# A mixture-of-experts kernel: results scattered by token row, a fifth slot for expert weights, and a mixer's products in another order

## What was changed

Four things change.

- Results are scattered by token. `y_rows` in DRAM shrinks to 1024 rows of 4 KB, seen as 2048 of 2 KB, one for each pair of token and choice. A table `dest` gives, for each of the 48 possible windows and each of 128 partitions, the half row that it belongs to, or a number out of range where the slot isn't the expert's own. It is made by inverting the positions with a one-hot matmul. The stores (and the tail's, now on GpSimd) are indirect DMAs with a bounds check, and rows out of range are left out.
- The fetch needs no gather any more: SP loads whole tiles.
- A fifth slot of the ring lies in `xn` (gate and up) and in a new buffer `last_down`. It is filled with expert 4 once the sorted rows are stored; the loop loads from expert 5 on.
- In `hgrn` the eight state products of a chunk come first, then the eight with the values, one bank after the other. The zero fill of spare rows goes.

```diff
@@ -26,12 +26,13 @@
-RING = 4
+RING = 5
+IN_RING = 4
 TAILS = 1 + SLOTS // WIN
+TILES = E - 1 + TAILS
+Y_TOP = 2 * T
...
-        self.y_rows = nc.dram_tensor("moe_y_rows", (WIN * (E + TAILS - 1), D), F32, kind="Internal").ap()
+        self.y_rows = nc.dram_tensor("moe_y_rows", (2 * Y_TOP, D // 2), F32, kind="Internal").ap()
...
@@ -205 (constants) @@
-            nc.vector.memset(b.ring[:, RING_END - ZEROS:RING_END], 0.0)
@@ -412 (even_project, sync) @@
-            spill = b.y_rows[WIN * E:WIN * (E + TAILS - 1), :].rearrange("(p q r) n -> q p (r n)", p=P, r=ZEROS // D)
-            for q in range(spill.shape[0]):
-                sp.dma_start(spill[q], b.ring[:, RING_END - ZEROS:RING_END]).then_inc(zeroed, 16)
...
@@ -616 (even_project, vector) @@
-            dve.wait_ge(zeroed, 16 * (WIN * (TAILS - 1) * D // (P * ZEROS)))
@@ -1208,13 +1203,13 @@
                 for i in range(4):
                     for g in range(2):
                         nc.tensor.matmul(b.bank[4 + g][:, 64 * i:64 * i + 64], QE[64 * g:64 * g + 64, i, P * c:P * c + P],
-                                         S[64 * g:64 * g + 64, i, :], start=True, stop=False)
-                    for g in range(2):
+                                         S[64 * g:64 * g + 64, i, :], start=(i == 0), stop=False, skip_group_check=True)
+                for g in range(2):
+                    for i in range(4):
                         h = 2 * i + g
                         last = nc.tensor.matmul(b.bank[4 + g][:, 64 * i:64 * i + 64], AT[:, c % 2, 4 * g + i, :],
-                                                m.I[:, c, 64 * h:64 * h + 64], start=False, stop=True)
-                        if i == 3:
-                            last.then_inc(o_made, 1)
+                                                m.I[:, c, 64 * h:64 * h + 64], start=False, stop=True, skip_group_check=True)
+                    last.then_inc(o_made, 1)
@@ -1345,7 +1340,12 @@
-        w_gate, w_up, w_down = expert_places(b)
+        in_ring = expert_places(b)
+        last_gate, last_up = (xn[:, 2 * n:2 * n + 2, :].rearrange("p i d -> p (i d)").rearrange("p (k f) -> p k f", k=KD)
+                              for n in range(2))
+        last_down = sb("last_down", 2, D)[:, :, :]
+        w_gate, w_up, w_down = ([part[:, s] for s in range(IN_RING)] + [last]
+                                for part, last in zip(in_ring, (last_gate, last_up, last_down)))
...
-        x_rows, rows = b.x_rows, b.y_rows
...
@@ -1404,6 +1415,11 (moe, sync) @@
                 sp.wait_ge(sorted_, 16 * 2 * NT)
                 for n in range(8):
                     sp.dma_start(staged[n], x_rows[P * n:P * n + P, :]).then_inc(tile_in[n], 16)
+                for part, places, src in zip(range(3), (w_gate, w_up, w_down), expert_weights(b, layer, IN_RING)):
+                    sp.dma_start(places[IN_RING], src).then_inc(arrived[IN_RING][part], 16)
...
+                nc.gpsimd.iota(ids_int[:, 0:2 * NT], [[2 * P, 2 * NT]], base=1, channel_multiplier=2).then_inc(ids, 1)
+                nc.gpsimd.iota(ids_int[:, 2 * NT:2 * NT + TILES], [[WIN, TILES]], base=0, channel_multiplier=0).then_inc(ids, 1)
+                nc.gpsimd.iota(ids_int[:, 2 * NT + TILES:], [[0, 2], [1, WIN]], base=0, channel_multiplier=0).then_inc(ids, 1)
@@ -1445,6 +1461,12 (tensor) @@
+                pe.wait_ge(placed, 1)
+                for n in range(2 * NT):
+                    last = nc.tensor.matmul(b.bank[0][:, 256:256 + TILES], in_slot[:, n, :], in_tile[:, n, :],
+                                            start=(n == 0), stop=(n == 2 * NT - 1))
+                last.then_inc(inverted, 1)
@@ -1476 (vector) @@
-                dve.wait_ge(ids, 3)
+                dve.wait_ge(ids, 6)
+                V.tensor_copy(token_of[:, :], ids_int[:, 0:2 * NT])
+                V.tensor_copy(tile_from, ids_int[:, 2 * NT:2 * NT + TILES])
+                V.tensor_copy(slot_ids, ids_int[:, 2 * NT + TILES:])
+                V.memset(half_less_1[0:64, :], -1.0)
+                V.memset(half_less_1[64:P, :], 0.0)
...
+                link(V.tensor_scalar(table_f[:, START:START + TAILS], table_f[:, START:START + TAILS], 0.0, float(SLOTS), ALU.max, ALU.min))
...
-                    link(V.reduce_sum(slot1[:, :], key[:, :, :], AX.X))
-                    link(V.tensor_copy(y_rows[:, NT * which:NT * which + NT], slot1[:, :]))
+                    link(V.reduce_sum(position[:, NT * which:NT * which + NT], key[:, :, :], AX.X))
+
+                def rows_of(t, n):
+                    return t.rearrange("p (n o) -> p n o", o=1).broadcast_to([P, 2 * NT, n])
+
+                def each(t, n):
+                    return t.rearrange("p (o n) -> p o n", o=1).broadcast_to([P, 2 * NT, n])
+
+                link(V.tensor_tensor(in_tile, rows_of(position[:, :], TILES), each(tile_from, TILES), ALU.is_ge))
+                link(V.reduce_sum(tile_of[:, :], in_tile, AX.X))
+                link(V.tensor_scalar(tile_of[:, :], tile_of[:, :], 1.0, float(WIN), ALU.subtract, ALU.mult))
+                link(V.tensor_tensor(position[:, :], position[:, :], tile_of[:, :], ALU.subtract))
+                link(V.tensor_tensor(in_tile, rows_of(tile_of[:, :], TILES), each(tile_from, TILES), ALU.is_equal))
+                link(V.tensor_tensor(in_tile, in_tile, rows_of(token_of[:, :], TILES), ALU.mult))
+                V.tensor_tensor(in_slot, rows_of(position[:, :], P), each(slot_ids, P), ALU.is_equal).then_inc(placed, 1)
+                dve.wait_ge(inverted, 1)
+                link(V.tensor_copy(dest_f, b.bank[0][:, 256:256 + TILES]))
+                link(V.tensor_scalar(none, dest_f, 0.0, float(4 * Y_TOP), ALU.is_equal, ALU.mult))
+                link(V.scalar_tensor_tensor(dest_f, dest_f, half_less_1[:, :], none, ALU.add, ALU.add))
+                link(V.tensor_copy(dest[:, :], dest_f))
@@ -1588 (expert loop, sync) @@
-            def row_block(e):
-                return rows[bass.ds(e * WIN, WIN), :].rearrange("s (h c) -> h s c", h=2)
...
                 for e in range(RING, LAST):
                     s, src = e % RING, expert_weights(b, layer, e)
                     sp.wait_ge(up_made, e - RING + 1)
-                    sp.dma_start(w_gate[:, s], src[0]).then_inc(arrived[s][0], 16)
-                    sp.dma_start(w_up[:, s], src[1]).then_inc(arrived[s][1], 16)
...
@@ gpsimd @@
+                def scatter(result, to):
+                    return nc.gpsimd.indirect_dma_start(rows, bass.IndirectOffsetOnAxis(to, 0), result, None,
+                                                        bounds_check=2 * Y_TOP - 1, oob_is_err=False)
+
                 def store(e):
                     pool.wait_ge(y_ready, e + 1)
-                    pool.dma_start(row_block(e), y[e % Y_BUFS]).then_inc(stored[e % Y_BUFS], 16)
+                    scatter(y[e % Y_BUFS], dest[:, e:e + 1]).then_inc(stored[e % Y_BUFS], 16)
+
+                def tail_copy(at):
+                    nc.gpsimd.tensor_copy(xw[LAST % 2], xs[:, :, bass.ds(at, WIN)]).then_inc(tail_xw, 1)
...
-                with pool.Fori(0, look_up(pool, TOTAL, 1, TAILS)) as t:
-                    at = look_up(pool, START + t, 0, SLOTS)
-                    pool.wait_ge(tail_up, t + 1)
-                    nc.gpsimd.tensor_copy(xw[LAST % 2], xs[:, :, bass.ds(at, WIN)]).then_inc(tail_xw, 1)
+                tail_copy(look_up(pool, START, 0, SLOTS))
                 for e in range(LAST - 3, LAST):
                     store(e)
+                with pool.Fori(0, look_up(pool, TOTAL, 1, TAILS)) as t:
+                    pool.wait_ge(tail_y_ready, t + 2)
+                    pool.sem_inc(tail_seen, 1)
+                    scatter(tail_y, tail_dest[:, :]).then_inc(tail_stored, 16)
+                    at = look_up(pool, START + 1 + t, 0, SLOTS)
+                    pool.wait_ge(tail_up, t + 2)
+                    tail_copy(at)
+                    pool.wait_ge(tail_stored, 16 * t + 16)
+                    pool.sem_inc(tail_free, 1)
+                for n in range(Y_BUFS):
+                    pool.wait_ge(stored[n], 16 * len(range(n, LAST, Y_BUFS)))
+                pool.sem_inc(all_stored, 1)
@@ scalar @@
-                tails = look_up(act, TOTAL, 1, TAILS)
-                with act.Fori(0, tails) as t:
+                with act.Fori(0, look_up(act, TOTAL, 1, TAILS)) as t:
                     act.wait_ge(tail_gate, t + 1)
                     nc.scalar.activation(silu, in_gate[:, 0:P], ACT.Silu).then_inc(tail_silu, 1)
-                    act.wait_ge(tail_y_ready, t + 2)
-                    act.dma_start(row_block(t + LAST), tail_y).then_inc(tail_stored, 16)
-                for n in range(Y_BUFS):
-                    act.wait_ge(stored[n], 16 * len(range(n, LAST, Y_BUFS)))
-                act.wait_ge(tail_stored, 16 * tails + 16)
-                act.sem_inc(all_stored, 1)
@@ vector @@
+                dve.sem_inc(tail_free, 1)
...
-                    dve.wait_ge(tail_stored, 16 * t + 16)
```

(18 more changed lines are left out.)

53 lines of the change are left out of this document (31 added, 22 removed).

## What the kernel has to compute

```python
gate = p_top * softmax(f_val)                 # two fine choices in one group
for each token and its two experts e:
    hid = silu(x @ w_gate[e]) * (x @ w_up[e]) # 1024 -> 256
    y  += gate * (hid @ w_down[e])            # 256 -> 1024
h = h + y
```

## Where the time went without the edit

| | |
|---|---|
| time, median of 3 runs | 1573.62 us (1571.77 to 1573.69) |
| the profiled execution | 1569.76 us, span 1567.5 us |
| TensorE busy | 1233.7 us, 79% of the span |
| VectorE, ScalarE, GpSimd | 34%, 17%, 9% |
| weights of experts, 192 loads of 1 MB | some 24 us each from issue to landing |
| HBM | 264.97 MB read, 33.82 MB written |

### Its profile

The page is one execution under the profiler, slowest core; times in us unless marked ns, Lnnn a source line. Parts: engine busy times, 40 slices in busy tenths (PEclk is TensorE's granted clock), DMA queues, the critical chain, the costliest instruction groups (busy, mean ns, idle before and its releaser), DMA issues. The chain is left out here.

```text
span 1567.5 us, 21378 instructions
## 1 busy us (share of the span) xinstructions
PE 1233.7 (79%) x9050; PEld 763.8 (49%) x9050; DVE 534.7 (34%) x1028; ACT 259.3 (17%) x436; POOL 137.9 (9%) x203
## 2 busy tenths in 40 slices
PE   5999999968793787777619999999788288677770
PEld 3445446967442664554414444546553166455550
DVE  2466533354416311111144325702631531111113
ACT  2432132131011000000023136012411100000001
POOL 0000000000002121111120000000000212111112
PEclk9999999985796899999959999999999699999995
DMA  6312230030073699999851211220316369999985
GB/s 256 108 54 81 81 81 2 2 108 2 33 290 109 243 400 402 403 402 401 325 180 71 80 54 54 68 80 1 108 64 258 120 247 402 402 403 401 402 309 180
DMA packets 128469, 300.40 MB, mean 192 GB/s; under 512 B 62159, under 2 KB 63286, under 8 KB 111478
## 3 DMA queue, kind: packets, MB, share of 16 engines
q1 hardware_dynamic: 90066, 265.24, 44.2%
q0 software_dynamic: 37472, 33.26, 6.6%
q10 hardware_dynamic: 836, 0.54, 0.1%
HBM read 264.97 MB, written 33.82 MB: 191 GB/s over the span
## 5 line engine op out<-in xcount | busy, mean ns | idle before, releaser
L1658 PE MATMUL psum<-ring,moe_spare 128*64 128x128 f32 x4096 | 270.4, 289 | 115.3 <-issue 91.6
L1658 PEld LDWEIGHTS psum<-ring,moe_spare 128*64 128x64 f32 x4096 | 242.5, 145 | 174.3 <-issue 136.4
L1977 PE MATMUL psum<-ring,w_odd 128*128 128x512 f32 x448 | 192.6, 592 | 0.0
L487 PE MATMUL psum<-ring,w_even 128*128 128x512 f32 x416 | 179.4, 592 | 1.6 <-PEq L234 1.0
L1977 PEld LDWEIGHTS psum<-ring,w_odd 128*128 128x128 f32 x448 | 85.0, 190 | 106.7 <-issue 106.7
L487 PEld LDWEIGHTS psum<-ring,w_even 128*128 128x128 f32 x416 | 78.9, 190 | 100.5 <-issue 99.7
L1668 PE MATMUL psum<-ring,moe_spare 128*64 128x512 f32 x512 | 120.9, 593 | 2.7 <-DVE moe_spare L1741 2.7
L1721 ACT ACTIVATE moe_spare<-psum 128x128 f32<-128x128 f32 x62 | 17.2, 278 | 460.8 <-PE psum L1658 460.8
L1741 DVE COPY moe_spare<-psum 128x128 f32<-128x128 f32 x64 | 18.6, 291 | 190.7 <-PE psum L1663 190.7
L1752 DVE COPY moe_hT<-psum 128x512 f32<-128x512 f32 x62 | 42.9, 691 | 90.8 <-PE psum L1668 90.8
L1738 DVE TENSOR_TENSOR moe_spare<-moe_spare,psum 128x128 f32<-128x128 f32 x64 | 18.5, 288 | 144.6 <-PE psum L1658 144.6
(11 more groups left out here) (509 smaller groups left out, 1495.9 us busy)
## 6 DMA issues: line engine op xcount, KB each, us to landing
ring<-in_moe_w_gate SPq DMA_DIRECT2D x64, 1024.0 KB, 24.7
ring<-in_moe_w_up SPq DMA_DIRECT2D x64, 1024.0 KB, 24.3
ring<-in_moe_w_down SPq DMA_DIRECT2D x64, 1024.0 KB, 23.7
w_odd<-in_od_w_in SPq DMA_DIRECT2D x8, 2048.0 KB, 8.2
moe_y_rows<-moe_hT POOLq DMA_DIRECT2D x62, 256.0 KB, 24.2
w_even<-in_ev_w_in SPq DMA_DIRECT2D x7, 2048.0 KB, 8.2
moe_y_rows<-ring SPq DMA_DIRECT2D x4, 1024.0 KB, 7.3
w_even<-in_ev_w_out SPq DMA_DIRECT2D x2, 2048.0 KB, 10.6
```

Of the source, the lines that this page charges most:

```text
L487: last = nc.tensor.matmul(bank, w[:, k, P * jj:P * jj + P], m.hT[:, k, :], start=(k == 0), stop=(k == KD - 1))
L1658: last = nc.tensor.matmul(bank[WIN * f:WIN * f + WIN, 0:P], x[:, k, :], w[:, k, P * f:P * f + P], start=(k == 0), stop=(k == KD - 1))
L1977: last = nc.tensor.matmul(bank, w[:, k, P * j:P * j + P], m.hT[:, k, :], start=(k == 0), stop=(k == KD - 1))
```

## Forecast, written ahead of the run

The expert loops were taken as bound by DMA transfers. Per layer -24 (loop), -3.5 (last store), -2.5 (fetch), +0.5 (routing) make -29.5; twice, -59 us from 1569.76 gives 1510.8, with 3.9 for the median 1515; range 1502 to 1543.

## Measured

The edit saved 4.5% of the run time.

The changed kernel takes 1501.93 us (median of four runs, 1500.53 to 1503.27) against 1572.69 for the kernel before (now the median of four, so 0.9 below the figure ahead of the prediction): a ratio of 0.9551, with an interval of 0.9534 to 0.9567, or 70.8 us less. The forecast was 1515, that is 59 us less: the sign and the main mechanisms held, and the gain was 12 us larger. The range went down to 1502, so the time lies at its very edge, for a reason that the range was not made for. The profiled execution took 1501.22 us (span 1499.5), 68.5 less than the profiled one of before.

A forecast was written before the change was run, and what follows sets the result against it.

The forecast's parts named there:

- ragged end: End of the expert loop, DMA at 92 GB/s from 775 to 782 us: evenly spread stores would give up to 5 us.
- The fifth slot: Expert loop: expert 4's weights load in an idle DMA gap, leaving 27 loads; minus 7.8 us of engine work a layer.
- the fifth rival: Expert 4 does not land in the idle gap; costs 7.8 us a layer, 1530 us; chance 0.05.
- The stores: Store queue in the expert loop: scatter of wanted rows only, dropped rows free; 28.7 becomes 10.7 us a layer, minus 18.0.
- the first rival: Dropped rows still travel, or valid slots meet on the same engines: 21.4 us, plus 10.4 a layer, 1535; chance 0.20.
- the second: The scatter costs what the old store did, for example with the same small packets: plus 17.5 a layer, 1550; chance 0.07.
- The loop: Expert loop: one expert fewer to load and cheaper stores, minus 24 us a layer, between minus 8 and minus 30.
- Last store: Layer's end, last copy to first fetch: 5.3 in place of 9.06 us, minus 3.5, between minus 1 and minus 5.
- Routing: VectorE's added routing operations, 9.3 us against a slack of 8.7: plus 0.5 us a layer, between 0 and 3.
- the third rival: GpSimd, computing scatter offsets, bounds the loop above 7 us a scatter; at 10 us a scatter some 1700 us; chance 0.06.
- the fourth: TensorE becomes the loop's bound, at 6.2 us an expert against a new need of 7.9; rejected, no chance given.
- The mixer's products: Even layer's mixer: reordered products keep their instructions; a tenth of 17.8 us either way is 1.8 us, taken as 0.

The follow-up runs named there:

- the split stores: Kernel before, with every store of expert results issued as two transfers of 64 partitions by 64 rows of 2 KB: 1542.9 us (0.9813).
- the order with five changes: Kernel before, with the second product of each head pair issued after the first product of the next pair: 1563.28 us (0.9946).
- the first two experiments: Kernel before with only the new order of the mixer's products, 1556.83 us; changed kernel with the old order of products, 1516.31 us.

## Looking back

### Why the prediction was right or wrong

- **The total.** Without the order of the products the marks moved by 56.9 us, where the sum has 59; that a time at the edge of the range came out of it is luck. The edge stood for a ragged end that vanishes and a shorter last store, and the loops (23.4 us on average) and the last stores (2.2) gave less than the forecast's 24 and 3.5. The order brought the time there.
- **The bound.** Right. The loops ran at the pace of their transfers before and do so after (share 1.02), and TensorE did not take over at 8.0 us an expert; the forecast was 7.9.
- **The fifth slot, -7.8 us of engine work a layer.** Right: 7.5 and 7.6 in the loops, 8.1 in the time. Expert 4's load fills the idle gap, so the fifth rival falls.
- **The stores, 28.7 to 10.7 us.** Right: 11.0. Dropped rows cost the queue about nothing, which refutes that half of the first rival, whose 21.4 is what the queue needs once nothing is dropped (20.3). Its other half, valid rows that meet on the same engines, would have made a loop 10.4 us longer than the forecast's; the loops are within 1.5 us of it. The packets are few, which refutes the second.
- **The loop, -24.** Measured -24.3 and -22.5. The ragged end and the uneven engines were taken to cancel. That each exists was not shown; the split stores hint at the first, as 7.8 us less of queue gave 9.0 to 9.9 of loop.
- **Last store, -3.5.** Too much: -2.1 and -2.3. The transfer did shrink (it lands in 2.3 us, even sooner than the 3.5 taken), but "a semaphore, the block's end, about 1.5 us", which no row had shown, was too little: from the landing to the first fetch it is 4.0 us (6.3 less 2.3), and 2.3 even with the wait off GpSimd. Another 0.9 us passes between the copy and the issue (749.02 to 749.88), where 0.25 was taken. The step should have asked who waits for the landing and what that engine does between the landing and the barrier.
- **Fetch, -2.5.** Right: -2.6 and -2.7, with the first add 5.0 us after the first issue.
- **Routing, +0.5.** Measured +1.3 and -1.8, and +1.3 and +0.3 in the second execution of the changed kernel: within chance. It was just covered as worked out: the last cast ends at 504.0, the first evacuation begins at 504.8.
- **GpSimd as the bound** (the third rival) falls: 0.98 us a scatter. TensorE as the bound (the fourth) too.
- **The mixer's products, 0 (plus or minus 1.8). This is the step that failed.** It was worth 14.4 to 15 us between medians and 11.5 us in the profiled scan, about the whole miss. The prediction took the mean duration of the second product's instructions and took it to hold in any order, "a tenth either way". Two things were not read. First, neighbours: in the order of time, the rows of 64 and of 128 rows alternate in groups of four instructions, and each change costs 0.19 us, 4.6 us in all. Second, clock and chain: TensorE has hardly any idle time through these chunks at a clock of 0.5 (one wait of 1.0 us), so the scan hangs on it. The other 6.9 us of the scan come with the clock. That TensorE's work in the gaps ahead changes it was shown by filling them. Whether and why it comes back sooner with the grouped products is open: among the profiled executions, the grouped order had it back within the scan in five of seven, and the pair order in one of three, late; but the order with five changes, nearly the pair order, had it back as soon as any and for longest. So the 4.6 us are shown to be the order's; that the clock's share is owed to the order rests on the medians of the first two experiments, and the order with five changes gained 8.2 us by its median too, with only 1.6 of them saved directly.

### What to carry to other kernels

An edit that only reorders instructions can have a price: read the neighbours in the order of time, not the mean of a line, and keep matmuls with equally tall stationary operands together (4.6 us of this kernel's time). Look at the granted clock of every serial stretch of TensorE; where it is at its lower level, work that fills the wait ahead of it can pay, if it fits the wait at the clock that it will get. When a transfer is shortened at a barrier, follow the landing to the engine that reports it, for a wait in GpSimd's loop cost 1.4 to 1.7 us more here than the same wait in ScalarE's.

### What the runs showed of the hardware

A change between matmuls of 64-row and 128-row stationary operands costs 0.19 us at 1.2 GHz; at a granted clock of 1.0 it is 0.14 us. There three of a chunk's four pairs take 2.87 us in the kernel with everything but the products (first fence), so four would take 3.8 us, and the grouped ones take 2.96 (second fence, the changed kernel); with five changes they take 3.54 (374.68 to 378.22 us).

```profile
380.96 0.44 PE L1205 MATMUL psum<-low,ring 64*128 64x64 f32 x4
...
383.83 0.47 PE L1205 MATMUL psum<-low,ring 64*128 64x64 f32 x4
```

```profile
375.38 1.11 PE L1205 MATMUL psum<-low,ring 64*128 64x64 f32 x16
...
378.34 0.69 PE L1216 MATMUL psum<-I,ring 128*64 128x64 f32 x16
```

A store whose pattern begins with a dimension of 2 needed over five times the packets of the same bytes in two even halves (13089 against 2437). An indirect scatter that drops half of its rows keeps its packet count (2480) and halves both its bytes (8.13 to 4.09 MB) and its queue time (20.3 to 11.0 us).
